# Attention heads of a mixed transformer kernel: differential and grouped heads alternating unit by unit, memory heads alternating in pairs

## The chip, the cores and the metric

One core of a Trainium2 chip runs the whole program. The metric is the device time of one execution in microseconds (us), the median of several runs. TensorE is called PE, VectorE DVE, ScalarE ACT, GpSimd POOL, and SyncE SP.

## The reference

A batch of 512 tokens of width 1024 goes through two attention layers and then two blocks of feed-forward, state-space (S5) and convolution mixers. Only the attention layers matter here. Each projects the normed input to queries, keys, values and gates of three kinds of heads of width 64:

```python
# 6 differential heads, two 32-wide score maps each
p = softmax(q1 @ k1.T * 32**-0.5) - lam * softmax(q2 @ k2.T * 32**-0.5)
oa = rms_norm(p @ v, subln) * (1 - lambda_init) * silu(dgate)
# 6 grouped heads on 2 key/value heads, axial rotary positions
ob = (softmax(gq @ gk.T * 0.125) @ gv) * silu(ggate)
# 4 memory heads over 256 memory rows
om = (softmax(mq @ mk.T * 0.125) @ mv) * silu(mgate)
x = x + rms_norm(concatenate([oa, ob, om]) @ w_out, post_norm)
```

## The kernel before

The kernel is one program with an instruction stream for each engine, written out by hand; the order of each stream is the order of the Python loops that emit it, and semaphores join them. Matmuls that need full precision are made of three passes with a high and a low part of each operand.

A **unit** is one head times one tile of 128 queries; a layer has 16 heads x 4 tiles = 64 units, numbered u in the order of the list `UNITS` (L1331): differential heads 0 to 5 (units 0 to 23), grouped heads 6 to 11 (24 to 47), memory heads 12 to 15 (48 to 63). A unit goes through these steps:

- scores (PE, L1612 to L1614): three matmuls of 512 columns into one of four PSUM banks; a differential unit has two parts and so two banks. A memory unit has 256 columns.
- maxima (DVE, L1977), one reduction a part; exps (ACT, L1807), with the sum of each row.
- sums (DVE, L1992, L1995): the reciprocals. Then the scaling: for grouped and memory units on POOL (L1511); for differential units `scale_first` on ACT (L1796) and `combine` on DVE (L2003), which joins the two parts.
- transposes (PE, L1641): four blocks of 128x128 into bank 4 or 5, by the parity of u; `turned` copies them to the tile PT, on ACT (L1817) or, in odd differential units, on DVE (L1986).
- values (PE, L1653): for each half of a head (two units), matmuls of 256 columns into bank 6 or 7; `outputs` (DVE, L2014, L2017) takes a finished head from there.

All loops run over u with fixed lags. In its slot u PE emits scores(u), then values when unit u-6 ends a half head, then transposes(u-3). DVE's loop u emits maxima(u), combine(u-2), turned(u-4), sums(u-1), outputs. ACT's loop u emits turned(u-4), exps(u), scale_first(u-1). PT holds one head, so a copy waits for the values of the head before (semaphore pv).

Around them: `output_norms` (PE, three matmuls with the tile perm ahead of unit 48, L1622), `output_rms` (ACT) and `output_norm` (DVE, L2023, L2025) norm the differential outputs; `mix_high` (ACT, L1841) and `mix_low` (DVE, L2030) split the eight 128-row tiles of the gated output for the output projection, whose matmuls wait for them one by one in the order 0 to 7. `ahead(15)` and `low_w(15)` split a block of weights at units 50 and 51.

In the first layer, DVE also works out parameters of the S5 mixer (`par_input_dve`, L1452) between the weight split `low_w(14)` and `evict(11)` (L1883), the last eviction of the input projection, whose banks the first scores need; and ACT waits for them (semaphore frac) ahead of the last four gates.

Of the kernel before, what the change touches and what calls it, by code (L numbers as in the profile page):

```python
# [13 lines left out]
P = 128  # L14
# [81 lines left out]
def program(nc, io, stages=FULL):  # L96
    ctx = ExitStack()
    with ctx:
# [56 lines left out]
        PT = sb("PT", [P, 4, T], F32, ra)  # L155
# [56 lines left out]
        stats = sb("stats", [P, 4, 8], F32, rb)  # L212
# [100 lines left out]
        def col(name, k, n=0):  # L313
# [12 lines left out]
                         s=91, e=91, nb=64, p=24, pn=40, rsum=64, scaled=24, qh=14, ql=14, pt=64, pt_a=52, pt_d=12, pv=32, o=16, osq=3, orms=3, og=3,  # L326
# [56 lines left out]
        def pe_block256(pe, b, slot, j, mh, ml, n=T, arrive=None, rows=range(KD), middle=None):  # L383

            pe.wait_ge(l_done, b + 1)
            for o in range(2):
                if o and middle:
                    middle()
                acc = bank[2 * slot + o][:, 0:n]
                if not isinstance(j, int) or j + o >= 4:  # L390
                    pe.wait_ge(acc_read, j + o - 3)
                for k in range(KD):
                    if arrive is not None and o == 0:
                        pe.wait_ge(ss(*arrive), at(*arrive, k + 1))
                    mm = mm3(pe, acc, (slot, k * 256 + o * P), mh[:, k, 0:n], ml[:, rows[k], 0:n], k == 0, k == KD - 1)
                mm.then_inc(mm_done, 1)
# [601 lines left out]
        def out_pe(pe, s, b, j, arrive, mh=XH, ml=XL, rows=range(KD)):  # L998
            for i in range(2):
                pe_block256(pe, b + i, i, j + 2 * i, mh, ml, arrive=arrive if i == 0 else None, rows=rows)  # L1000
# [333 lines left out]
        DIFF_UNITS = sum(len(HEADS[h][0]) == 2 for h, t in UNITS)  # L1334
        NORM_U = 48
# [5 lines left out]
        MIX_AT = {53: 0, 54: 1, 55: 2, 56: 3, 57: 4, 58: 5, 66: 6}  # L1341
        SQUARE_AT = {33: 0, 35: 1, 37: 2}
# [5 lines left out]
        def by_dve(u):  # L1348

            return u < DIFF_UNITS and u % 2 == 1  # L1350

        def by_act_to(u):

            return sum(not by_dve(x) for x in range(u + 1))

        def by_dve_to(u):

            return sum(by_dve(x) for x in range(u + 1))
# [94 lines left out]
        def par_input_dve(dve, s):  # L1453
# [5 lines left out]
            stt(dve, NR, T0, -2.0, NR, ALU.mult, ALU.add)  # L1459
            tt(dve, SN, SN, MAG, ALU.mult)  # L1460
# [4 lines left out]
            dve.drain()  # L1465
            tt(dve, FR, NR, AR, ALU.mult)
# [27 lines left out]
        def attn_pool(pool, s):  # L1494
# [12 lines left out]
            for u in range(DIFF_UNITS, len(UNITS)):  # L1507
# [3 lines left out]
                pool.tensor_tensor(e, e, stats[:, 3, m % 8:m % 8 + 1].to_broadcast([P, nk * P]), ALU.mult)\  # L1511
# [3 lines left out]
        def attn_pe(pe, s):  # L1515
# [82 lines left out]
            def scores(u):  # L1598
                h, t = UNITS[u]
                if t == 0:  # L1600
                    pe.wait_ge(ss(s, "ql"), at(s, "ql", 6 if h < 6 else 11 if h < 12 else 14))
# [23 lines left out]
            def wait_turned(eng, u):  # L1625

                if by_dve_to(u):
                    eng.wait_ge(ss(s, "pt_d"), at(s, "pt_d", by_dve_to(u)))
                if by_act_to(u):
                    eng.wait_ge(ss(s, "pt_a"), at(s, "pt_a", by_act_to(u)))  # L1630
# [14 lines left out]
            def values(h, half):  # L1645
                _, v, nk, _ = HEADS[h]
                wait_turned(pe, 4 * h + 2 * half + 1)
# [4 lines left out]
                for c in range(nk):  # L1652
                    mm = pe.matmul(out, v(c), PT[:, c, cols], start=(c == 0), stop=(c == nk - 1))  # L1653
                mm.then_inc(ss(s, "pv"), 1)

            for u in range(len(UNITS) + LAG_V):
# [4 lines left out]
                if u >= LAG_V and (u - LAG_V) % 2 == 1:  # L1661
# [4 lines left out]
            out_pe(pe, s, b0 + 14, j0 + 28, (s, "mixl"), PRr, PRr, GATES)  # L1666

        def attn_act(act, s):
# [117 lines left out]
            if s == stages[0]:  # L1786
                act.wait_ge(ss(s, "frac"), 1)
# [4 lines left out]
            def scale_first(u):  # L1792
# [3 lines left out]
                act.activation(e, e, ACT.Copy, scale=stats[:, 3, m % 8:m % 8 + 1]).then_inc(ss(s, "scaled"), 1)  # L1796

            def exps(u):
# [6 lines left out]
                for i in range(len(parts)):  # L1805
                    m = SCORE0[u] + i
                    act.activation(E[:, m % SLOTS, 0:nk * P], bank[score(u, i) % 4][:, 0:nk * P], ACT.Exp,  # L1807
                                   bias=stats[:, 1, m % 8:m % 8 + 1],
                                   accum_out=stats[:, 2, m % 8:m % 8 + 1]).then_inc(ss(s, "e"), 1)

            def turned(u):
# [3 lines left out]
                if h >= 1:  # L1815
                    act.wait_ge(ss(s, "pv"), at(s, "pv", 2 * h - 1 + t // 2))
                act.activation(PT[:, 0:nk, t * P:(t + 1) * P],  # L1817
# [3 lines left out]
            def output_square(n):  # L1821
                act.wait_ge(ss(s, "o"), at(s, "o", 6))
# [13 lines left out]
            def mix_high(k):  # L1836
                if k < 3:
                    act.wait_ge(ss(s, "og"), at(s, "og", k + 1))
                else:
                    act.wait_ge(ss(s, "o"), at(s, "o", 2 * k + 2))  # L1840
                act.activation(rest(k), PR[:, GATES[k], :], ACT.Copy).then_inc(ss(s, "mixh"), 1)  # L1841

            for u in range(n_u + LAG_S):
                if u >= LAG_S and not by_dve(u - LAG_S):
# [9 lines left out]
                if 1 <= u <= DIFF_UNITS:  # L1854
# [6 lines left out]
        def attn_dve(dve, s):  # L1861
# [105 lines left out]
            if s == stages[0]:  # L1967
                par_input_dve(dve, s)
            evict(11)

            def maxima(u):
                h, t = UNITS[u]
                parts, _, nk, _ = HEADS[h]
                for i in range(len(parts)):
                    c = (SCORE0[u] + i) % 8
# [5 lines left out]
            def turned(u):  # L1981
                h, t = UNITS[u]
                dve.wait_ge(ss(s, "pt"), at(s, "pt", u + 1))
                if h >= 1:
                    dve.wait_ge(ss(s, "pv"), at(s, "pv", 2 * h - 1 + t // 2))
                dve.tensor_copy(PT[:, :, t * P:(t + 1) * P],  # L1986
                                bank[4 + u % 2][:, :].rearrange("p (c n) -> p c n", c=4)).then_inc(ss(s, "pt_d"), 1)

            def sums(u):
                n, c = len(HEADS[UNITS[u][0]][0]), SCORE0[u] % 8  # L1990
# [8 lines left out]
            def combine(u):  # L1999

                m = SCORE0[u]
                dve.wait_ge(ss(s, "scaled"), at(s, "scaled", u + 1))
# [612 lines left out]
```

## Time and profile before

| | us |
|---|---|
| median of 3 runs (2976.31 to 2979.71) | 2977.48 |
| the profiled execution | 2967.97 |
| its span, first to last instruction | 2966.2 |
| PE busy (13748 matmuls) | 2786.2 (94%) |
| DVE busy | 1532.0 (52%) |
| ACT busy | 1117.0 (38%) |
| POOL busy | 540.9 (18%) |

The heads of the two attention layers run from 214.28 to 379.54 us and from 610.42 to 771.40 us of the span. The mean granted clock of PE over the span is 0.953 of 2.4 GHz. Busy shares are averages over stages with different limits, and a PE that is shown busy needn't be at its pace, since matmuls overlap; starts of successive steps tell its pace.

### The profile page before, as it was taken

How to read it: one execution, taken by the hardware profiler on the slowest of the kernel's cores; microseconds unless marked ns; L12 is line 12 of the kernel's file. 1: busy time of each engine (PE TensorE's matmuls, PEld its weight loads, DVE VectorE, ACT ScalarE, POOL GpSimd, SP SyncE). 2: the span in 40 equal slices, each digit the busy share in tenths (PEclk: the TensorE clock that was granted, in tenths of full speed). 3: DMA queues.
4: the chain of work that ended last, by engine and by line, in shares of the span. 5: the costliest groups of instructions: out<-in, count | busy, mean ns of one | idle time of the engine just before them, and what ended most of it. 6: DMA issues, size and time to landing. Idle time of an engine off the chain costs nothing.

```text
span 2966.2 us, 36130 instructions
## 1 busy us (share of the span) xinstructions
PE 2786.2 (94%) x13748; PEld 2287.6 (77%) x13748; DVE 1532.0 (52%) x2170; ACT 1117.0 (38%) x1860; POOL 540.9 (18%) x463
## 2 busy tenths in 40 slices
PE   6999999999999999988799999999999996999998
PEld 5766688766788888887588888888888884888887
DVE  4478454674564532756354442454433897544423
ACT  3247643376443322322333222332222566432222
POOL 1020420113268500144020000100000212200000
PEclk8998999989999999977799999999999997999999
DMA  4320023200144323522213223322333110133232
GB/s 134 100 71 1 15 73 100 71 29 1 43 103 150 114 85 100 152 63 61 87 62 99 85 90 89 105 80 91 95 88 88 58 56 29 57 99 95 81 97 68
DMA packets 292396, 234.77 MB, mean 79 GB/s; under 512 B 43683, under 2 KB 286060, under 8 KB 291756
## 3 DMA queue, kind: packets, MB, share of 16 engines
q1 hardware_dynamic: 289180, 219.49, 24.4%
q10 hardware_dynamic: 2016, 7.46, 0.8%
q0 software_dynamic: 1072, 6.10, 0.5%
q8 instruction: 82, 1.34, 0.2%
q14 instruction: 46, 0.38, 0.0%
HBM read 220.83 MB, written 12.19 MB: 79 GB/s over the span
## 4 chain that ended last, share of the span: by engine, by line
PE 79%; DVE 8%; issue 4%; ACT 4%; POOLq 2%; DVEq 1%; POOL 1%; SPq 0%; DMA 0%; ACTq 0%
PE bank L379 23%; PE bank L381 23%; PE bank L380 23%; PE bank L1653 3%; DVE WL L365 2%; PE bank L1641 1%; ACT WH L360 1%; PE bank L1612 1%; DVE stats L1977 1%; DVE CV L1135 1%; POOLq L2432 1%; POOLq L2430 1%; DVE XL L439 1%; DVEq L1994 1%; PE bank L1613 1%
## 5 line engine op out<-in xcount | busy, mean ns | idle before, releaser
L379 PE MATMUL bank<-XH,WH 128*128 128x512 f32 (+1 forms) x2496 | 942.7, 378 | 65.3 <-DVE WL L365 24.4
L381 PE MATMUL bank<-XH,WL 128*128 128x512 f32 (+1 forms) x2496 | 926.1, 371 | 0.0
L380 PE MATMUL bank<-XL,WH 128*128 128x512 f32 (+1 forms) x2496 | 923.5, 370 | 0.0
L365 DVE TENSOR_TENSOR WL<-raw,WH 128x2048 fp32r<-128x2048 f32 (+1 forms) x212 | 447.6, 2112 | 564.7 <-ACT WH L360 564.4
L379 PEld LDWEIGHTS bank<-XH,WH 128*128 128x128 f32 x2496 | 481.4, 193 | 157.5 <-DVE WL L365 35.6
L360 ACT ACTIVATE WH<-raw 128x2048 fp32r<-128x2048 f32 (+1 forms) x212 | 370.0, 1746 | 536.1 <-PE bank L381 536.1
L380 PEld LDWEIGHTS bank<-XL,WH 128*128 128x128 f32 x2496 | 482.0, 193 | 87.9 <-issue 3.3
L381 PEld LDWEIGHTS bank<-XH,WL 128*128 128x128 f32 x2496 | 481.3, 193 | 87.4
L379 PE MATMUL bank<-HH,WH 128*128 128x512 f32 (+1 forms) x792 | 295.1, 373 | 0.0
L381 PE MATMUL bank<-HH,WL 128*128 128x512 f32 (+1 forms) x792 | 293.0, 370 | 0.0
L380 PE MATMUL bank<-HL,WH 128*128 128x512 f32 (+1 forms) x792 | 291.4, 368 | 0.0
L985 POOL TENSOR_TENSOR ssq<-ssq,sq 128x512 f32<-128x512 f32 x24 | 30.9, 1288 | 1192.3 <-ACT sq L896 1192.3
L853 ACT ACTIVATE HH<-work 128x512 f32 (+1 forms) x88 | 55.7, 633 | 358.6 <-DVE work L939 358.0
L381 PEld LDWEIGHTS bank<-HH,WL 128*128 128x128 f32 x792 | 148.9, 188 | 29.2
L380 PEld LDWEIGHTS bank<-HL,WH 128*128 128x128 f32 x792 | 148.8, 188 | 28.4
L379 PEld LDWEIGHTS bank<-HH,WH 128*128 128x128 f32 x792 | 148.6, 188 | 27.1
L849 ACT ACTIVATE work<-work 128x512 f32<-128x512 f32 x88 | 55.2, 632 | 267.1 <-DVE work L932 267.1
L1977 DVE TENSOR_REDUCE stats<-bank 128x1 f32<-128x512 f32 (+1 forms) x176 | 108.0, 636 | 83.6 <-PE bank L1614 82.4
L937 DVE TENSOR_TENSOR work<-bank,rstd 128x512 f32<-128x512 f32 x88 | 60.8, 691 | 173.2 <-PE bank L381 168.8
L932 DVE TENSOR_TENSOR work<-bank,rstd 128x512 f32<-128x512 f32 x88 | 60.1, 687 | 161.8 <-PE bank L381 152.4
L1807 ACT ACTIVATE E<-bank,stats 128x512 f32<-128x512 f32 (+1 forms) x176 | 113.1, 646 | 58.1 <-DVE stats L1977 57.8
L1511 POOL TENSOR_TENSOR E<-E,stats 128x512 f32<-128x512 f32 (+1 forms) x80 | 75.9, 949 | 260.9 <-DVE stats L1992 260.5
(389 smaller groups left out, 3637.7 us busy)
## 6 DMA issues: line engine op xcount, KB each, us to landing
raw<-in_ffn_w_dram SPq DMA_DIRECT2D x88, 1024.0 KB, 5.3
raw<-in_ffn_w_dram SPq DMA_DIRECT2D x64, 704.0 KB, 4.6
raw<-in_w_in_dram SPq DMA_DIRECT2D x24, 1024.0 KB, 5.2
raw<-in_w_out_dram SPq DMA_DIRECT2D x8, 1024.0 KB, 5.1
raw<-in_cv_w_in_dram SPq DMA_DIRECT2D x8, 1024.0 KB, 5.5
cs_scr<-CSA ACTq DMA_DIRECT2D x8, 520.0 KB, 3.1
raw<-in_w_mem_kv_dram SPq DMA_DIRECT2D x4, 1024.0 KB, 5.4
raw<-in_s_w_in_dram SPq DMA_DIRECT2D x4, 1024.0 KB, 7.3
```

The costliest lines, as they stand in the source:

```text
L360: act.activation(WH[:, slot, 0:n * P], raw[:, slot, 0:n * P], ACT.Copy).then_inc(h_done, 1)
L365: dve.tensor_tensor(WL[:, slot, 0:n * P], raw[:, slot, 0:n * P], WH[:, slot, 0:n * P].bitcast(F32), ALU.subtract).then_inc(l_done, 1)
L379: pe.matmul(out, WH[:, slot, c:c + P], h, start=start, stop=False)
L380: pe.matmul(out, WH[:, slot, c:c + P], l, start=False, stop=False)
L381: return pe.matmul(out, WL[:, slot, c:c + P], h, start=False, stop=stop)
L853: act.activation(HH[:, bass.ds(2 * i + o, 1), :], work1[:, o, :], ACT.Copy).then_inc(ss(s, "hh"), 1)
L932: dve.tensor_tensor(work1[:, o, :], bank[o][:, :], rstd[:, :], ALU.mult).then_inc(acc_read, 1)
L937: dve.tensor_tensor(work1[:, o, :], bank[2 + o][:, :], rstd[:, :], ALU.mult).then_inc(acc_read, 1)
L1511: pool.tensor_tensor(e, e, stats[:, 3, m % 8:m % 8 + 1].to_broadcast([P, nk * P]), ALU.mult)\
L1653: mm = pe.matmul(out, v(c), PT[:, c, cols], start=(c == 0), stop=(c == nk - 1))
L1807: act.activation(E[:, m % SLOTS, 0:nk * P], bank[score(u, i) % 4][:, 0:nk * P], ACT.Exp, bias=stats[:, 1, m % 8:m % 8 + 1], accum_out=stat ...
L1977: ins = dve.tensor_reduce(stats[:, 1, c:c + 1], bank[score(u, i) % 4][:, 0:nk * P], AX, ALU.max, negate=True)
```

## The change

The list of units is reordered. Differential head n and grouped head n+6 form a pair, and their units alternate: even units below 48 are differential, odd ones grouped. Memory heads 12 and 13, then 14 and 15, alternate likewise in units 48 to 63. Heads are now counted by their place in this order, and `HEAD_IDS` gives the old number. PT holds two heads. DVE makes the copies (`turned`) of all differential units, ACT those of all others. The half heads of a pair end in neighbouring units, so values come in slots 4k and 4k+1. The norms of the differential outputs move from unit 48 to unit 56, the mixes to other units, and the output projection takes its tiles in the order of `MIX_ORDER`. In the first layer the parameter steps move from ahead of the last eviction into DVE's loops 12, 22 and 32, and ACT's wait for them is dropped. The lags 3, 4 and 6 stay.

```diff
-        PT = sb("PT", [P, 4, T], F32, ra)
+        PT = sb("PT", [P, 2, 4, T], F32, ra)
...
-        HEADS = [head(h) for h in range(NHEAD)]
-
-        UNITS = [(h, t) for h in range(NHEAD) for t in range(4)]
+        HEAD_IDS = [h for n in range(6) for h in (n, n + 6)] + list(range(12, NHEAD))
+        HEADS = [head(h) for h in HEAD_IDS]
+
+        UNITS = [(2 * q + i, t) for q in range(NHEAD // 2) for t in range(4) for i in range(2)]
...
-        NORM_U = 48
+        NORM_U = 56
...
-        MIX_AT = {53: 0, 54: 1, 55: 2, 56: 3, 57: 4, 58: 5, 66: 6}
-        SQUARE_AT = {33: 0, 35: 1, 37: 2}
+        MIX_ORDER = (3, 4, 5, 0, 1, 2, 6, 7)
+        MIX_AT = {26: 3, 42: 4, 55: 5, 61: 0, 62: 1, 63: 2, 66: 6}
+        SQUARE_AT = {48: 0, 50: 1, 54: 2}
...
+        def is_diff(u):
+            return HEAD_IDS[UNITS[u][0]] < 6
...
             def transposes(u):
                 h, t = UNITS[u]
-                if u < DIFF_UNITS:
-                    pe.wait_ge(ss(s, "p"), at(s, "p", u + 1))
+                if is_diff(u):
+                    pe.wait_ge(ss(s, "p"), at(s, "p", diff_to(u)))
                 else:
-                    pe.wait_ge(ss(s, "pn"), at(s, "pn", u + 1 - DIFF_UNITS))
+                    pe.wait_ge(ss(s, "pn"), at(s, "pn", u + 1 - diff_to(u)))
                 if u >= 2:
                     wait_turned(pe, u - 2)
...
-                if u >= LAG_V and (u - LAG_V) % 2 == 1:
+                if u >= LAG_V and UNITS[u - LAG_V][1] % 2 == 1:
                     values(UNITS[u - LAG_V][0], UNITS[u - LAG_V][1] // 2)
...
-            if s == stages[0]:
-                act.wait_ge(ss(s, "frac"), 1)
             for n in range(4, 8):
                 silu(n)
...
             low_w(14)
-            if s == stages[0]:
-                par_input_dve(dve, s)
             evict(11)
...
             def turned(u):
                 h, t = UNITS[u]
                 dve.wait_ge(ss(s, "pt"), at(s, "pt", u + 1))
-                if h >= 1:
-                    dve.wait_ge(ss(s, "pv"), at(s, "pv", 2 * h - 1 + t // 2))
-                dve.tensor_copy(PT[:, :, t * P:(t + 1) * P],
+                if h >= 2:
+                    dve.wait_ge(ss(s, "pv"), at(s, "pv", values_to(h - 2, t // 2)))
+                dve.tensor_copy(PT[:, h % 2, :, t * P:(t + 1) * P],
...
             for u in range(len(UNITS) + LAG_V + 1):
                 if u < len(UNITS):
                     maxima(u)
+                if s == stages[0] and u == 12:
+                    par_input_dve(dve, s)
+                if s == stages[0] and u == 22:
+                    par_scale_dve(dve, s)
+                if s == stages[0] and u == 32:
+                    par_ratio_dve(dve, s)
                 if u == 51:
                     low_w(15)
-                if 2 <= u < DIFF_UNITS + 2:
+                if 2 <= u < len(UNITS) + 2 and is_diff(u - 2):
                     combine(u - 2)
-                if LAG_S <= u < len(UNITS) + LAG_S and by_dve(u - LAG_S):
+                if LAG_S <= u < len(UNITS) + LAG_S and is_diff(u - LAG_S):
                     turned(u - LAG_S)
                 if 1 <= u <= len(UNITS):
                     sums(u - 1)
```

## Rows read from the trace of the kernel before

**Rows 1.** The page's chain that ended last, share of the span by engine.

```profile
PE 79%; DVE 8%; issue 4%; ACT 4%; POOLq 2%; DVEq 1%; POOL 1%; SPq 0%; DMA 0%; ACTq 0%
```

**Rows 2.** Stretches of the heads: length, busy us (instructions) by engine, clock, DMA.

```profile
214.28:247.20 32.92, 26.12 (x105) 16.97 (x104) 26.49 (x66) 23.21 (x53) 0.00 (x0) 0.64 0.10 33
...
348.10:379.54 31.44, 28.78 (x149) 21.38 (x149) 23.14 (x52) 23.75 (x66) 14.41 (x17) 1.00 0.11 34
610.42:636.71 26.29, 24.34 (x105) 16.16 (x104) 21.73 (x47) 21.56 (x50) 0.00 (x0) 0.68 0.00 1
636.71:675.00 38.29, 35.16 (x197) 24.59 (x196) 36.10 (x80) 32.76 (x77) 0.00 (x0) 0.96 0.00 1
675.00:737.12 62.12, 61.01 (x272) 41.92 (x271) 27.28 (x65) 36.92 (x82) 23.92 (x23) 0.97 0.00 1
737.12:771.40 34.28, 31.89 (x149) 23.14 (x149) 23.39 (x52) 24.23 (x66) 13.65 (x17) 0.90 0.10 32
```

**Rows 3.** In order of time, PE, grouped stage: start us, us, operation, count.

```profile
319.57 1.99 PE L1653 MATMUL bank<-PT,Vg 128*128 128x256 f32 x8
321.40 0.60 PE L1641 MATMUL bank<-ident,E 128*128 128x128 f32 x4
321.93 0.49 PE L1612 MATMUL bank<-roper 64*128 64x512 f32 x1
...
322.82 0.66 PE L1641 MATMUL bank<-ident,E 128*128 128x128 f32 x4
323.41 0.49 PE L1612 MATMUL bank<-roper 64*128 64x512 f32 x1
```

**Rows 4.** In order of time: DVE's chain ahead of a transpose; a grouped maximum.

```profile
274.49 1.27 DVE L1977 TENSOR_REDUCE stats<-bank 128x1 f32<-128x512 f32 x2
275.69 0.73 DVE L2003 SCALAR_TENSOR_TENSOR E<-E,stats 128x512 f32<-128x512 f32 x1
276.35 0.68 DVE L1986 COPY PT<-bank 128x512 f32<-128x512 f32 x1
...
277.12 0.63 PE L1641 MATMUL bank<-ident,E 128*128 128x128 f32 x4 [0.85 <-DVE E L2003]
...
322.93 0.69 DVE L1977 TENSOR_REDUCE stats<-bank 128x1 f32<-128x512 f32 x1 [2.48 <-PE bank L1614]
```

**Rows 5.** Three stretches as in Rows 2, and two PE steps.

```profile
251.99:255.40 3.41, 2.22 (x16) 1.41 (x16) 3.33 (x8) 2.48 (x7) 0.00 (x0) 1.00 0.00 0
255.41:258.82 3.41, 3.41 (x11) 2.29 (x8) 3.33 (x8) 3.25 (x9) 0.00 (x0) 0.50 0.00 0
...
753.76:760.58 6.82, 6.82 (x21) 4.40 (x20) 4.70 (x13) 5.07 (x17) 2.58 (x3) 0.50 0.01 2
...
254.29 0.63 PE L1641 MATMUL bank<-ident,E 128*128 128x128 f32 x4 [1.19 <-DVE E L2003]
...
289.50 3.68 PE L1653 MATMUL bank<-PT,Vd 128*128 128x256 f32 x8
```

**Rows 6.** In order of time, start of the first layer's heads.

```profile
215.61 0.23 DVE L1383 TENSOR_TENSOR smt<-smt,par 128x64 f32<-128x64 f32 x1
...
217.44 0.23 DVE L1383 TENSOR_TENSOR par<-smt,smr 128x64 f32<-128x64 f32 x1
...
220.42 0.79 PE L1612 MATMUL bank<-PRr 32*128 32x512 f32 x1 [5.17 <-DVE PR L1883]
```

**Rows 7.** In order of time, norms and the first memory units.

```profile
345.43 1.88 PE L1622 MATMUL bank<-sq,perm 128*128 128x512 f32 x4
...
348.10 0.38 PE L1612 MATMUL bank<-work2r,work1r 64*128 64x256 f32 x1
...
352.26 0.45 ACT L1807 ACTIVATE E<-bank,stats 128x256 f32<-128x256 f32 x1
...
354.45 0.73 DVE L2023 SCALAR_TENSOR_TENSOR sq<-PR,headg,sq 128x512 f32<-128x512 f32 x1
...
356.13 0.41 DVE L1977 TENSOR_REDUCE stats<-bank 128x1 f32<-128x256 f32 x1
```

More of the change, by code:

```diff
@@ L381, in mm3, with pe_block256 @@
             return pe.matmul(out, WL[:, slot, c:c + P], h, start=False, stop=stop)
-        def pe_block256(pe, b, slot, j, mh, ml, n=T, arrive=None, rows=range(KD), middle=None):
+        def pe_block256(pe, b, slot, j, mh, ml, n=T, arrive=None, rows=range(KD), middle=None, order=range(KD)):
             pe.wait_ge(l_done, b + 1)
@@ L391, in pe_block256 @@
                     pe.wait_ge(acc_read, j + o - 3)
-                for k in range(KD):
+                for n_k, k in enumerate(order):
                     if arrive is not None and o == 0:
-                        pe.wait_ge(ss(*arrive), at(*arrive, k + 1))
-                    mm = mm3(pe, acc, (slot, k * 256 + o * P), mh[:, k, 0:n], ml[:, rows[k], 0:n], k == 0, k == KD - 1)
+                        pe.wait_ge(ss(*arrive), at(*arrive, n_k + 1))
+                    mm = mm3(pe, acc, (slot, k * 256 + o * P), mh[:, k, 0:n], ml[:, rows[k], 0:n], n_k == 0,
+                             n_k == KD - 1)
                 mm.then_inc(mm_done, 1)
@@ L996, in out_sp, with out_pe @@
                 load_block(sp, b + i, i % 2, raw3(i % 2, KD), w3[:, :, i * 256:(i + 1) * 256])
-        def out_pe(pe, s, b, j, arrive, mh=XH, ml=XL, rows=range(KD)):
+        def out_pe(pe, s, b, j, arrive, mh=XH, ml=XL, rows=range(KD), order=range(KD)):
             for i in range(2):
-                pe_block256(pe, b + i, i, j + 2 * i, mh, ml, arrive=arrive if i == 0 else None, rows=rows)
+                pe_block256(pe, b + i, i, j + 2 * i, mh, ml, arrive=arrive if i == 0 else None, rows=rows,
+                            order=order)
             for h in range(2):
@@ L1340, in program, with col_of, diff_to, values_to @@
         SLOTS = 8
-        MIX_AT = {53: 0, 54: 1, 55: 2, 56: 3, 57: 4, 58: 5, 66: 6}
-        SQUARE_AT = {33: 0, 35: 1, 37: 2}
+        MIX_ORDER = (3, 4, 5, 0, 1, 2, 6, 7)
+        MIX_AT = {26: 3, 42: 4, 55: 5, 61: 0, 62: 1, 63: 2, 66: 6}
+        SQUARE_AT = {48: 0, 50: 1, 54: 2}
+        def col_of(u, i=0):
+            return 2 * (u % 8) + i
+        def is_diff(u):
+            return HEAD_IDS[UNITS[u][0]] < 6
+        def diff_to(u):
+            return sum(is_diff(x) for x in range(u + 1))
+        def values_to(h, half):
+            return VALUES_OF.index((h, half)) + 1
         def score(u, i):
             return SCORE0[u] + i + (3 if u >= NORM_U else 0)
[L1348 to L1358, printed above, removed]
+        def turned_by_act(u):
+            return u + 1 - diff_to(u)
         def ms_buf(n):
@@ L1506, in attn_pool @@
                 pool.tensor_tensor(low, x, high.bitcast(F32), ALU.subtract).then_inc(ss(s, "ql"), 1)
-            for u in range(DIFF_UNITS, len(UNITS)):
+            for u in range(len(UNITS)):
+                if is_diff(u):
+                    continue
                 m, nk = SCORE0[u], HEADS[UNITS[u][0]][2]
@@ L1652, in values @@
                 for c in range(nk):
-                    mm = pe.matmul(out, v(c), PT[:, c, cols], start=(c == 0), stop=(c == nk - 1))
+                    mm = pe.matmul(out, v(c), PT[:, h % 2, c, cols], start=(c == 0), stop=(c == nk - 1))
                 mm.then_inc(ss(s, "pv"), 1)
```

67 lines of the change are left out of this document (36 added, 31 removed).

## The prediction

> **What bounds the kernel now.** Start with the page's chain that ended last: TensorE (PE) holds 79% of it, VectorE (DVE) 8% [rows 1]. So a change pays only where PE waits or runs at its lower clock. Next, the table of stretches over the two attention layers, cut at the first score matmul of units 0, 10, 24, 48 and at the first output-projection matmul [rows 2]. A unit is one head times 128 queries. It shows four things. (1) The first layer's fill takes 32.92 us, the second's 26.29, both with a mean clock under 0.7. (2) In the differential stage DVE is busy 36.10 of 38.29 us for 14 units, 2.73 us a unit. (3) In the grouped stage PE is busy 61.01 of 62.12 while DVE has 27.28. (4) The memory stage takes 31.44 and 34.28; the longer one has clock 0.90.
>
> PE's own pace is read from its time-ordered rows in the grouped stage [rows 3]: values to transposes 1.83, transposes to scores 0.53, scores to transposes 0.89, transposes to scores 0.59, and scores to values as scores to transposes, 0.88. That is 4.72 for two units, 2.36 a unit. A differential unit costs PE the same: its two score parts sit on different rows and their six matmuls overlap.
>
> **The pairing, first by throughput.** DVE's busy time is 36.10/14 = 2.58 a differential unit and 27.28/24 = 1.14 a grouped one; alternating, 1.86 on average, under PE's 2.36. ACT has 32.76/14 = 2.34 and 36.92/24 = 1.54, mean 1.94. So no engine but PE is full, and what the second layer now pays above PE's pace goes: 38.29 - 14 x 2.36 = 5.3 in the differential stage, and 62.12 - 24 x 2.36 - 2.7 = 2.8 in the grouped one, where 2.7 is the three norm matmuls (345.43 to 348.10) [rows 2, 3, 7]. Together 8.1 a layer.
>
> **Then by order, which decides.** The loop over u issues scores(u), then values if unit u-6 ends a half head, then transposes(u-3). Before, every second slot has values, so one value step lies in every two slots. After, the half heads of a pair end together: slots 4k and 4k+1 have values, 4k+2 and 4k+3 have none. Even units are differential. In slot 4k+3 PE comes to transposes(4k), and these need combine(4k) and, for their bank, the copy turned(4k-2). All differential copies now are DVE's, and both stand in DVE's loop 4k+2 behind maxima(4k+2), which waits for scores(4k+2). Between those scores and those transposes PE has only transposes(4k-1) and scores(4k+3): 0.89 + 0.59 + 0.89 = 2.36 us. DVE's chain is longer [rows 3, 4]: scores to the first maximum 1.00 (321.93 to 322.93), two maxima 1.20 (274.49 to 275.69), combine 0.66 (to 276.35), copy 0.68, and 0.09 until the transposes start (277.12): 3.63. PE waits 1.27 us, once in four units. DVE being idle elsewhere does not help, since the chain starts at the scores. In slots 4k and 4k+1 a value step of 1.83 covers the same chain. The waits come at k = 2 to 11, ten a layer: 12.7 us. So the pairs run at 9.44 + 1.27 = 10.7 us per four units, as the differential stage alone does (38.29/14 x 4 = 10.9), and the grouped half loses its 9.44.
>
> A case at the edge: the GpSimd scaling of grouped units starts after the reciprocal behind the copy and ends before the next combine, so I take nothing for the two running together; no row shows them together, and if they met, the combine could be longer or not at all: 0 to 0.3 each, up to 6 us in all.
>
> **The parameter steps of the first layer.** PE's second unit waited 5.17 us for the eviction that stood behind them [rows 6]; ACT's wait for them goes too. What is late next is what the second layer shows: first exponentials behind their table load. So the fill becomes 26.29: -6.6. The steps come back in loops 12, 22 and 32. Loops 12 and 32 are of the form 4k, where PE has two value steps on the way to the next transposes, 0.88 + 1.83 + 0.53 + 0.88 + 1.83 = 5.95 us against a chain of 3.63, so 2.3 is free, and the groups (four and eight steps of about 0.3) fit. Loop 22 is of the form 4k+2: the group there, 215.61 to 217.44, adds its 1.83 to that wait [rows 6]. Net -4.8.
>
> **Norms and mixes in the memory stage.** The three norm matmuls move from unit 48 to 56, the same 2.7 us. After them the first exponential of a memory unit ends 4.6 us behind its scores (348.10 to 352.26 + 0.45), and three output norms take DVE 1.68 each (354.45 to 356.13) [rows 7]. Before, grouped transposes and two value steps of 1.83 lay under this; after, only memory steps, about half as long. I walk it to 2.4 us more a layer; bounds 0 (the tail has slack) and 5 (each of the three norms shows in full). Three mixes move to loops 26, 42 and 55, where ACT and DVE have room: nothing; without that room they would cost about 0.7 each. The output projection takes them in arrival order: nothing, since the last mix is last as before. The weight split at units 50 and 51 keeps its place, and no DMA or queue is reordered.
>
> **The clock.** In the differential stage the granted clock was 1.00 while PE waited 1.19 us for a transpose, and 0.50 in the next 3.41 us (1.2 GHz in place of 2.4) [rows 5]. Eight such waits of 0.6 us or more stand there at full clock, in both layers (254.29, 266.45, 277.12, 288.06, 643.47, 654.40, 659.81, 677.08; the first is shown); four of them, 254.29, 288.06, 659.81 and 677.08, had such a fall right behind. At the lower clock a value step takes 3.68 in place of 1.99, so a fall of 3.41 costs about 1.7 where PE is the pace. The new waits are longer (1.27), and the stretch without a value step around them is 0.53 + 0.89 + 0.59 + 0.89 + 1.27 + 0.56 + 0.89 = 5.6 us, against some 4.0 before. I take a fall behind three quarters of the 20 waits: 15 x 1.7 = 25.5 us. Bounds: none extra, 0; and one of 6.8 us behind each, as at 753.76 [rows 5], 20 x 3.4 = 68.
> The Trainium skill (TensorE: Matmul & The Clock Gate, A second HAM failure mode: psum-queue depth-cycling) says that frequent short idle spells between matmul groups make the clock swing between its two levels; the falls in the trace agree, and by it the upper half of these bounds is nearer.
>
> **The sum.** Per layer -8.1 + 12.7 + 2.4 = +7.0. First layer: +7.0 - 4.8 = +2.2. Second: its memory stage held a 6.8 us fall, 34.28 - 31.44 = 2.8, which I count among the falls to come and take out here: +4.2. Both: +6.4, with the falls +32. The profiled execution took 2967.97 (span 2966.2); it would become 3000. The median shown is 2977.48, 9.5 above that execution; I add the change to the median: **3009 us**, slower by 1.1%.
>
> **Rivals.**
> - *The waits come, the clock holds.* For it: in the grouped stage and behind four of the eight waits it held. Against: longer stretches without value steps. +6.4: 2984, at the edge of no change.
> - *The regimes level out and no wait shows* (faster). One mechanism: the copies and combines reach PE in time in slot 4k+3, because the scores before run early. It decides from a chain of 2.36 us instead of 3.63. For it: DVE would be busy only 1.86 of 2.36 a unit. Against: the chain is fixed by rows and begins with PE's own scores. Without the waits (-25.4) and their falls: 6.4 - 25.4 = -19, 2958. The Trainium skill (Perfetto Trace Analysis, Optimization Strategy) says that where the most contended engine changes over time, interleaving the regimes may help; this is that outcome, and the stage table agrees that the bound engine changes.
> - *Each wait brings a long fall.* +6.4 + 68: 3052. For it: at the lower clock the steps without values double, and the fall at 753.76 lasted 6.8. Against: all falls in the differential stage past the fill were of 3.4.
> - *The first layer's fill isn't shortened* (the change not doing what it says): another release of PE's first units is as late. +6.6 on the forecast, 3016.
>
> **How the numbers follow.** Chances: forecast 0.50, clock holds 0.18, levelled 0.14, long falls 0.14, fill 0.04. The range goes from the clock holding, (2984, less 4.8 for the memory stage and 6 for what a measurement can't tell, 2973), to midway between forecast and long falls with the 6 us of the combine (about 3040). It leaves out most of the levelled case and the top of the long falls. A measurement here tells about 0.2%, 6 us. Faster: the levelled case but for a tenth, 0.13. Same: the clock holding, with its sum near the bound, and the rest of the levelled one, 0.18. Slower: 0.69.
>
> **What would show it.** In the trace after: transposes of every fourth unit with about 1.3 us idle before, released by DVE's copy; ten a layer; pairs at 10.7 us per four units at full clock; a granted clock well under 0.95 between units 10 and 48; the first layer's second unit within 1 us of its first. Transposes without idle would make it wrong on the side of faster; a clock near 1.00 in that stretch would leave +6.

## The result and the profile after

The changed kernel takes 3014.45 us (median of 4 runs, 3007.69 to 3018.85), the kernel before 2977.35 beside it. The ratio is 1.0122, with an interval of 1.0097 to 1.0146: slower by 1.2%. The profiled execution took 3007.69 (span 3005.9; before, 2967.97 and 2966.2), so the comparisons of rows below add up to 39.7 us. In what follows, *before* and *after* name the two kernels and their profiles, and a *fall* is a stretch in which the granted clock is 1.2 in place of 2.4 GHz (0.50 in the tables).

The table of stretches of after, cut at the same places as [rows 2] but for unit 24 (first score matmul of units 0, 10 and 48 of each layer, first output-projection matmul; the columns are start:end, length, busy us with instruction counts of PE, PE's weight loads, DVE, ACT, POOL, then granted clock and DMA):

```profile
213.39:241.14 27.75, 26.09 (x91) 16.15 (x90) 17.41 (x39) 18.15 (x41) 4.16 (x4) 0.63 0.11 38
241.14:358.06 116.92, 102.62 (x468) 70.77 (x468) 78.40 (x179) 63.13 (x151) 19.26 (x19) 0.87 0.00 1
358.06:399.49 41.43, 39.11 (x164) 28.31 (x163) 24.48 (x56) 27.90 (x71) 13.22 (x18) 0.84 0.08 26
629.56:657.11 27.55, 26.48 (x91) 16.39 (x90) 16.75 (x37) 17.54 (x40) 4.16 (x4) 0.63 0.00 1
657.11:770.54 113.43, 101.01 (x469) 69.83 (x468) 74.54 (x162) 63.04 (x151) 19.27 (x19) 0.88 0.00 1
770.54:809.48 38.94, 36.14 (x163) 25.89 (x163) 24.48 (x56) 27.68 (x71) 13.22 (x18) 0.91 0.08 28
```

The stretches from unit 10 to unit 48 of before, each in one row:

```profile
247.20:348.10 100.90, 96.09 (x468) 66.35 (x467) 63.36 (x144) 69.61 (x159) 23.91 (x23) 0.97 0.00 1
636.71:737.12 100.41, 96.17 (x468) 66.51 (x467) 63.37 (x144) 69.68 (x159) 23.92 (x23) 0.97 0.00 1
```

Against these and [rows 2]: the fills went from 32.92 and 26.29 to 27.75 and 27.55. Units 10 to 48 (the middle stretches) went from 100.90 and 100.41 to 116.92 and 113.43. The memory stages went from 31.44 and 34.28 to 41.43 and 38.94, but 4.5 us of that is moved work: the norm matmuls (2.7, [rows 7]) and one value step more behind unit 48 (1.83, [rows 3]). With this put back the middle stretches lost 20.5 and 17.5 us and the memory stages 5.5 and 0.1. The sum, -5.2 + 1.3 + 20.5 + 17.5 + 5.5 + 0.1, is the whole 39.7. Ahead of, between and behind the two layers' heads the profiles differ by -0.9, -0.8 and +1.6 us, which cancel.

The list of PE's waits in the second layer's middle stretch has a single row (line, releaser: us in total, times, longest). There are ten waits, all at a transpose, all released by DVE's copy; the first layer has ten as well:

```profile
PE bank L1661 <- DVE PT L2002: 12.4, 10, 1.3
```

One of them in order of time (start us, us, engine, line, operation, count, idle before and its releaser):

```profile
667.87 0.50 PE L1632 MATMUL bank<-PRr 32*128 32x512 f32 x2
...
668.87 1.29 DVE L1993 TENSOR_REDUCE stats<-bank 128x1 f32<-128x512 f32 x2 [1.61 <-PE bank L1634]
...
670.08 0.74 DVE L2019 SCALAR_TENSOR_TENSOR E<-E,stats 128x512 f32<-128x512 f32 x1
...
670.74 0.68 DVE L2002 COPY PT<-bank 128x512 f32<-128x512 f32 x1
...
671.57 0.63 PE L1661 MATMUL bank<-ident,E 128*128 128x128 f32 x4 [1.25 <-DVE PT L2002]
```

Read downwards, this is the chain of [rows 4] with the same durations: scores, two maxima 1.00 us later, combine, copy, transpose. The bracket on the maxima shows DVE idle for 1.61 us before them: DVE isn't short of time, it is waiting for the scores.

The clock, in three stretches of the second layer (columns as above):

```profile
690.90:694.30 3.40, 2.63 (x16) 1.41 (x14) 2.22 (x4) 0.94 (x4) 0.00 (x0) 1.00 0.00 0
694.30:701.10 6.80, 6.32 (x19) 4.45 (x20) 4.79 (x11) 3.87 (x10) 1.97 (x2) 0.50 0.00 0
701.10:706.00 4.90, 4.90 (x28) 3.48 (x27) 1.16 (x4) 1.99 (x4) 0.11 (x1) 1.00 0.01 2
```

This fall begins inside a wait (the transposes at 694.78 come after 1.25 us idle). Between units 10 and 48 there are eleven such falls, six in the first layer and five in the second: five of 3.4 us and six of 6.8, 58 us at 1.2 GHz in all. All six of the longer ones begin inside a wait, all five of the shorter ones 1.0 to 1.8 us behind the end of one.

### The profile page after: what moved, and what is told of

The parts are those of the page before. It is cut to its first block, busy times and chain, and to the rows that moved or that the text cites. A ratio compares the mean times of both kernels' runs of the same rounds, so it can differ in the third digit from the quotient of the medians.

```text
span 3005.9 us, 36083 instructions
## 1 busy us (share of the span) xinstructions
PE 2812.5 (94%) x13748; PEld 2303.3 (77%) x13748; DVE 1547.7 (51%) x2194; ACT 1103.5 (37%) x1836; POOL 538.6 (18%) x463
## 4 chain that ended last, share of the span: by engine, by line
PE 81%; DVE 7%; issue 4%; ACT 3%; POOLq 2%; POOL 1%; DVEq 1%; SPq 0%; DMA 0%; ACTq 0%
PE bank L379 22%; PE bank L380 22%; PE bank L381 22%; PE bank L1673 4%; PE bank L1661 2%; DVE WL L365 2%; PE bank L1632 2%; ACT WH L360 1%; PE bank L1634 1%; PE bank L1633 1%; DVE XL L440 1%; DVE CV L1137 1%; POOLq L2455 1%; POOLq L2453 1%; DVEq L539 1%
```

## Experiments

Each experiment starts from the changed kernel unless it says otherwise. Eleven runs of the kernel before, taken beside some of them, lie between 2962.03 and 2979.42 us, so where an experiment has a single run its time alone doesn't tell a few us, and the rows decide. "Part of 48 units" is the time from the first score to the first memory score; in after it is 144.67 us in the first layer and 140.98 in the second.

**The order of the value steps.** The value steps of the odd unit of a pair are put one slot later, so that every second slot has one, as before the change:

```diff
+        def value_slot(u):
+            return u + LAG_V + u % 2
+        VALUES_AT = {value_slot(u): u for u, (h, t) in enumerate(UNITS) if t % 2 == 1}
...
-                if u >= LAG_V and UNITS[u - LAG_V][1] % 2 == 1:
-                    values(UNITS[u - LAG_V][0], UNITS[u - LAG_V][1] // 2)
+                if u in VALUES_AT:
+                    values(UNITS[VALUES_AT[u]][0], UNITS[VALUES_AT[u]][1] // 2)
...
```

(DVE's `outputs` of these heads come a loop later with them.)

> The values of the grouped and odd memory heads come one slot later, so that every second slot of PE has a value step, as before the change; nothing else moves. Theory (order): the 1.25 us waits of PE come from DVE's chain scores, maxima, combine, copy, which has no value step beside it in slots 4k+2 and 4k+3; with one there the chain (3.63) is shorter than PE's work (4.14), so the waits go, the falls of the clock that follow them go too, and units 10 to 48 take about 88 us in each layer in place of 116.9 and 113.4. Both layers together 54 us less than the changed kernel: about 2960, faster than before the change. Rival (pairing): alternating the two kinds of head costs PE or DVE more than their steps say, the waits only show it; then the waits move to other slots and the stretch stays above 105 us, the time above 2995.

Measured: 2966.03 us (median of 6 runs), ratio to before 0.9964, interval 0.9952 to 0.9977. The second layer (fill, units 10 to 48, memory stage):

```profile
611.95:638.43 26.48, 24.48 (x83) 14.79 (x82) 16.16 (x35) 16.08 (x37) 4.16 (x4) 0.61 0.00 1
638.43:728.55 90.12, 90.12 (x476) 63.32 (x475) 74.78 (x164) 64.28 (x154) 19.72 (x19) 1.00 0.00 1
728.55:768.31 39.76, 37.52 (x163) 26.86 (x163) 24.01 (x57) 27.80 (x70) 13.25 (x18) 0.87 0.09 27
```

In the middle stretch PE is busy for all of its 90.12 us, at full clock. The prediction's pace of 2.36 us a unit makes 38 x 2.36 = 89.7. The stretch has 19 value steps, as before the change; after has 18 there and one more in the fill, so it is the 48 units together that compare with after: 116.61 us against 140.98. So the pairing alone costs nothing in this stretch; the loss was the place of the value steps. That one edit turns 1.2% slower into 0.4% faster. The first layer keeps three waits of 0.62, 1.62 and 1.78 us, at the three groups of parameter steps, and a fall of 3.4 us at each; see below.

**A shorter chain in two ways.** First, the combine moved to DVE's loop before, ahead of the maxima (and the copy too):

```diff
+                if LAG_S <= u < len(UNITS) + LAG_S and is_diff(u - LAG_S):
+                    turned(u - LAG_S)
...
-                if 2 <= u < len(UNITS) + 2 and is_diff(u - 2):
+                if 2 <= u < len(UNITS) + 2 and is_diff(u - 2) and u % 4 == 0:
                     combine(u - 2)
-                if LAG_S <= u < len(UNITS) + LAG_S and is_diff(u - LAG_S):
-                    turned(u - LAG_S)
...
+                if 1 <= u <= len(UNITS) and is_diff(u - 1) and u % 4 == 1:
+                    combine(u - 1)
```

> The place of the values stays as in the changed kernel; on DVE the copy goes ahead of the maxima in its loop, and the combine of units 4k goes to the end of loop 4k+1, so that the transposes of slot 4k+3 no longer stand behind the maxima of unit 4k+2. Theory (order): no wait in slot 4k+3, units 10 to 48 in 88 to 93 us a layer, time near 2962. This also parts two causes of the falls: if they come from the waits, there is none in this stretch; if they come from the stretch without a value step (4.35 us here without the wait, against 5.6), a few stay and the stretch takes 95 to 105 us. Rival (pairing): no gain, above 2995.

Measured (one run): 2974.03 us. The second layer has no idle of 0.5 us or more at a transpose and no fall in its middle stretch, yet its 48 units take 122.76 us, 6.2 more than with the value steps spread (116.61). The rows tell where it went:

```profile
694.40 0.49 PE L1632 MATMUL bank<-ssqr,PRr 32*128 32x512 f32 x1
...
695.75 0.50 PE L1632 MATMUL bank<-ssqr,PRr 32*128 32x512 f32 x1 [0.40 <-ACT E L1825]
```

The second score part of a differential unit now waits for ACT's exponential to free its bank. The two parts, which otherwise run together (`x2` in one 0.50 us row of after, 667.87 above), then run one after the other. So the chain behind the scores left DVE and came back through ACT. That exponential in turn waits for DVE's maxima, which now stand behind the combine and the copy. In the second layer's middle stretch the parts of nine of the 19 differential units start 0.34 to 1.36 us apart, 6.4 us in all, where those of the others start together; with the value steps spread all 19 do. That makes up the 6.2 us. (The first layer keeps two falls of 3.4 us.) The expected 2962 us missed this.

Second, the copy alone moved ahead of the maxima, the combine left behind them:

```diff
+                if LAG_S <= u < len(UNITS) + LAG_S and is_diff(u - LAG_S):
+                    turned(u - LAG_S)
                 if u < len(UNITS):
                     maxima(u)
...
-                if LAG_S <= u < len(UNITS) + LAG_S and is_diff(u - LAG_S):
-                    turned(u - LAG_S)
```

> On DVE only the copy goes ahead of the maxima; the combine stays behind them. It measures one link of the chain. Theory: the chain loses the copy's 0.68 and ends with the combine instead, so the wait in slot 4k+3 becomes 1.25 - 0.6 = 0.6 to 0.65 us, twenty times; fewer falls; time between 2975 and 3002. Rival: the combine waits for ACT's scaling and not for DVE's maxima, then the wait stays at 1.25 and the time at 3014.

Measured (one run): 2974.49 us. The wait list of the second layer:

```profile
PE bank L1661 <- DVE E L2019: 5.6, 10, 0.6
```

Still ten waits, each of 0.54 to 0.56 in place of 1.25 us: 0.69 less, which is the copy's 0.68. The releaser in the row changed from the copy (`PT`) to the combine (`E`). So this piece of the chain counts as the prediction added it; the other pieces were not taken out one by one. Of falls only one was left in both middle stretches.

**The clock apart from the waits.** In every fourth slot two spare matmuls on data already there are put in front of the waiting transposes; they write to a bank that is not read before it is written again:

```diff
+                if 11 <= u < 48 and u % 4 == 3:
+                    pe.wait_ge(ss(s, "o"), at(s, "o", 2 * ((u - 11) // 8) + (u - 11) % 8 // 4))
+                    for n in range(2):
+                        pe.matmul(bank[6][:, 256:512], ident[:, :], Vm[:, n, :], start=(n == 0), stop=(n == 1))
                 if LAG_T <= u < len(UNITS) + LAG_T:
                     transposes(u - LAG_T)
```

> Two matmuls of 128x256 whose result nobody reads are added on PE in each slot 4k+3 from 11 to 47, ahead of the transposes that wait; they last about 1.0 us and end before the wait does. All else as in the changed kernel. It parts the price of the falls from that of the waits. Theory: the falls come from PE's waiting, so with PE at work the clock stays at 1.00 between units 10 and 48, the transposes still start no earlier after their scores than before, and the stretch takes 100 us in the second layer and 102 in the first (in place of 113.4 and 116.9): about 28 us less, near 2986. Rival: the falls have another cause (the rate of score and transpose steps alone, or the input projection's heat), they stay, and the time stays at 3010 to 3018.

Measured (one run): 2982.86 us. One slot, and the second layer's middle stretch:

```profile
666.44 1.13 PE L1686 MATMUL bank<-Vm,ident 128*128 128x256 f32 x4
667.76 0.63 PE L1661 MATMUL bank<-ident,E 128*128 128x128 f32 x4 [0.19 <-DVE PT L2006]
...
642.52:743.73 101.21, 99.31 (x508) 68.53 (x507) 74.34 (x162) 62.49 (x151) 19.27 (x19) 1.00 0.00 1
```

The transposes come as late as before (10.77 us apart in both kernels: 667.76 and 678.53 here, 660.80 and 671.57 in after), but the clock is 1.00 throughout, and the first layer's middle stretch has no fall either. The parts of 48 units go to 130.77 and 128.98: the falls cost 13.9 and 12.0 us, 25.9 together. Of the 24.4 us that the spread value steps bring in the second layer (140.98 to 116.61), 12.0 are thus falls, and the other 12.4 are as much as the ten waits (12.4 in the list above). That PE does useless work in a wait and the kernel becomes 25 us faster (span 2981.1 against 3005.9) shows that the falls are a cost of their own.

**The parameter steps.** They are put back where the kernel before has them:

```diff
             low_w(14)
+            if s == stages[0]:
+                par_input_dve(dve, s)
+                par_scale_dve(dve, s)
+                par_ratio_dve(dve, s)
             evict(11)
...
             ahead(14)
+            if s == stages[0]:
+                act.wait_ge(ss(s, "frac"), 1)
```

> This is the changed kernel with the small-table steps put back to where the kernel before has them (VectorE ahead of the last tile's eviction, and ScalarE's wait for their end ahead of the last four gates). By the prediction's step the first layer's fill is 6.6 us longer (27.75 to about 34.4 us from the first score to unit 10) and the wait of 3.08 us at 283.6 us falls to the 1.25 us of the other nine: +6.6 - 1.8 = +4.8 us, 3008 to 3013 us beside the profiled 3007.7 of the changed kernel. Rival (the fill is set by something else, such as the values that now start a slot later): fill stays 27.5 to 28.5 us and the time falls by 2 us, about 3006 us.

Measured (one run): 3016.01 us, above the 3008 to 3013 expected, and inside the spread of the changed kernel's own runs. By the rows the heads of both layers take 4.4 us longer than in after (3.6 of it in the first layer's 48 units), near the +4.8 of the expectation; the other 3.9 of the 8.3 us between the spans lie outside the heads. The first layer's fill, and its second unit:

```profile
214.72:248.86 34.14, 28.23 (x90) 17.34 (x89) 21.56 (x56) 19.12 (x43) 4.16 (x4) 0.60 0.10 31
...
220.96 0.76 PE L1632 MATMUL bank<-roper 64*128 64x512 f32 x1 [5.28 <-DVE PR L1903]
```

The fill is 34.14 us (34.4 expected, 27.75 in after), the 5.17 us of [rows 6] are there again as 5.28, and all ten waits of this layer are 1.25. So moving the steps gives 6.4 us in the fill and takes 1.8 at loop 22. The memory stages have the same code as in after, but in this run no fall begins in them; only the end of one from the stretch before, 5.4 us, reaches into each. The list of PE's waits in the first layer's then shows three transposes behind ACT, of 2.06, 1.38 and 0.44 us:

```profile
362.96:403.30 40.34, 35.90 (x164) 25.73 (x163) 24.04 (x56) 27.60 (x70) 12.84 (x18) 0.93 0.08 27
...
PE bank L1661 <- ACT PT L1837: 3.9, 3, 2.1
```

On top of the spread value steps, the 17 operations are then set one at the end of every second loop from 11 to 43 instead of in three groups:

```diff
-                if s == stages[0] and u == 12:
-                    par_input_dve(dve, s)
...
+                if s == stages[0] and 11 <= u < 45 and u % 2 == 1:
+                    par_step_dve(dve, s, (u - 11) // 2)
```

> This is e1_values_alternate with the 17 operations of the three moved steps on small tables spread out, one at the end of every second loop from 11 to 43 instead of 4, 5 and 8 together in loops 12, 22 and 32. In e1 the first layer's 48 units take 125.51 us and the second's, which has no such steps, 116.61; the first has waits of 0.62, 1.62 and 1.78 us at the three places and a low of 3.4 us behind each. Theory (a bunch of them, 0.2 to 0.6 us each, holds up the maxima behind it on VectorE by more than the slack of one slot, a single one doesn't): the three waits and lows go, the first layer's 48 units take 117 to 118 us, in all about 2958 us. Rival (VectorE has no slack in any slot, so that spread steps cost as much as bunched ones, 17 x 0.3 = 5 us): the 48 units take 122 to 125 us, in all 2963 to 2966 us.

Measured (one run): 2958.15 us. The first layer's 48 units take 116.45 instead of 125.51 us, as long as the second's, and the three waits and their falls are gone. Groups of 1.2 to 2.2 us delay DVE's work behind them by more than a slot's slack; single operations don't.

**The memory stage.** On top of the spread value steps, the closing exponentials of the norms go between those of the units, one each:

```diff
                 if u < n_u:
                     exps(u)
+                if NORM_U <= u < NORM_U + 3:
+                    output_root(u - NORM_U)
```

> This is e1_values_alternate with one more edit: on ScalarE the three closing Exp of the output norms no longer stand together ahead of the exponentials of unit 56, but one each behind the exponentials of units 56, 57 and 58. In e1 TensorE waits 1.91 us at the first transpose after the norms in both layers, and lows of 13.7 and 10.2 us at 1.2 GHz begin within 1 us behind it. Theory (that wait is the three Exp, 1.15 + 0.61 = 1.76 us, standing ahead of unit 56's exponentials, and the lows come from it): the wait falls to about 0.15 us, the lows go, and the memory stage goes from 40.74/39.76 us to about 33 (1.76 us and half of the lows less), in all 2966 - 2 x 1.76 - 0.5 x 23.9 = about 2950 us. Rival (the lows come from the slow stretch of small work there and not from the wait): only the waits go, about 2962 us. Rival (the wait is for the Ln of the norms, which hold three of the four score banks): nothing changes, 2966 us.

Measured (one run): 2956.16 us. In order of time, ACT and PE behind the norms, then the second layer's memory stage:

```profile
742.93 0.47 ACT L1830 ACTIVATE E<-bank,stats 128x256 f32<-128x256 f32 x1
743.40 0.62 ACT L1858 ACTIVATE sq<-sq 128x512 f32<-128x512 f32 x1
744.43 0.41 PE L1666 MATMUL bank<-ident,E 128*128 128x128 f32 x2 [0.87 <-POOL E L1536]
752.63 0.41 PE L1666 MATMUL bank<-ident,E 128*128 128x128 f32 x2 [1.37 <-ACT PT L1840]
...
721.47:758.25 36.78, 33.28 (x164) 23.79 (x163) 24.39 (x57) 27.67 (x70) 12.88 (x18) 1.00 0.09 30
```

The wait fell from 1.91 to 0.87 us, and new ones of 1.37 and 0.97 came later; PE's idle time in the stage rose from 2.24 us (39.76 - 37.52) to 3.50. The falls of 13.7 and 10.2 us are gone, and the stage is 36.78 us in both layers (40.74 and 39.76 before the edit). The expected 33 us was too low mainly since it left out the new waits. So what the edit gained here is the time of the falls.

In the other experiment the mix in loop 55 goes to loop 59, behind the norms, again on top of the spread value steps:

```diff
-        MIX_AT = {26: 3, 42: 4, 55: 5, 61: 0, 62: 1, 63: 2, 66: 6}
+        MIX_AT = {26: 3, 42: 4, 59: 5, 61: 0, 62: 1, 63: 2, 66: 6}
```

> This is e1_values_alternate with one mix moved on ScalarE and VectorE from loop 55 to loop 59, behind the norms instead of directly ahead of them. In e1 its 0.63 us stand directly ahead of the table load of the norms (744.64, the load at 745.56), and TensorE waits 1.91 us at the first transpose after the norms. Theory (the norms' chain on ScalarE sets that wait, and the prediction was wrong to cost this mix at nothing): norms and the exponentials behind them come about 0.65 us earlier, the wait falls to 1.2 to 1.3 us, and the memory stage is 0.6 us shorter, more if a low goes. Rival (the mix fills a time in which ScalarE waits for the norm matmuls anyway): the wait stays at 1.9 us.

Measured (one run): 2961.86 us. The wait went from 1.91 to 1.05, one of 1.97 came at 752.11, and the stages took 37.55 and 37.56 us, with one fall of 3.4 us left in the first layer's:

```profile
743.31 0.41 PE L1666 MATMUL bank<-ident,E 128*128 128x128 f32 x2 [1.05 <-ACT PT L1840]
752.11 0.41 PE L1666 MATMUL bank<-ident,E 128*128 128x128 f32 x2 [1.97 <-ACT PT L1840]
```

Both edits point to ACT's chain at the norms as what sets the wait. Both moved part of it to a later place. No run fills the wait in this stage with work, as was done above, so that the falls here come from the wait is argued.

**All together.** The two edits (norms, parameter steps) on the spread value steps:

> Both edits on e1_values_alternate: the three closing Exp of the norms put between the exponentials of units 56 to 58, and the 17 small-table operations spread over loops 11 to 43. Theory: the two gains add, 2966 - 8 - 16 = about 2942 us, 0.988 of the kernel before. Rival (only waits go and the lows stay): about 2955 us, 0.9925.

Measured: 2951.15 us (median of 6 runs), ratio 0.9926, interval 0.9906 to 0.9947. The 48 units take 116.66 and 116.05 us, the memory stages 36.77 each, all without a fall behind the fill. It is 9 us above the expectation, since the memory stages gave 4.0 and 3.0 us instead of 8 each.

With the moved mix as well:

> This is e7_both with the same mix moved from loop 55 to 59. Theory: its wait of 0.87 us at the first transpose after the norms falls to about 0.25 us, the one of 1.38 us eight us behind it stays, the memory stage goes from 36.77 to about 36.1 us, in all about 2950 us, which the times can't tell from e7_both (2951), only the rows can. Rival (the mix then holds up the exponentials of unit 60 in the same stage): memory stage 36.8 us or more.

Measured: 2946.67 us (median of 4 runs), ratio 0.9906, interval 0.9879 to 0.9933; the times don't tell it from the version without the mix. The first wait after the norms fell to about 0.3 us, and the later one grew from 1.38 to 1.97 us. The memory stages are 36.51 and 36.71 (the second with a fall of 3.4 us), between the theory's 36.1 and the rival's 36.8 and nearer the rival: most of the moved mix is paid back in the same stage.

## Why the prediction was right, point by point

**It was right in sign, size and main mechanism**: 3009 forecast, 3014.45 measured; +32 forecast and +39.7 measured between the profiled executions. By its steps:

- *The pairing by throughput (-8.1 a layer)*: right. With waits and falls away the second layer's units 10 to 48 take 90.12 us. That stretch has the 19 value steps of before, but no norms, so the step says 100.41 - 2.7 - 8.1 = 89.6.
- *The order of slots (+1.27, ten a layer)*: right. Ten waits of 1.24 to 1.26 us, a period of 10.77 us (10.7 forecast). The spread value steps show the cause, and in the copy-first run the wait is shorter by just the copy.
- *GpSimd scaling beside the combine (0 to 0.3 each)*: nothing. None of the 48 combines of after has a POOL operation beside it, and they take 0.74 us where [rows 4] have 0.73. What a meeting would cost stays open.
- *The parameter steps (-6.6 and +1.83)*: the wait at loop 22 is 3.08 us, 1.83 more than the other nine. These are its rows; the four table operations and the reciprocal stand between the maxima and the combine:

```profile
280.33 0.21 DVE L1395 TENSOR_TENSOR smt<-smt,par 128x64 f32<-128x64 f32 x1
...
281.52 0.55 DVE L1479 RECIPROCAL smt<-smt 128x64 f32<-128x64 f32 x1
282.15 0.75 DVE L2019 SCALAR_TENSOR_TENSOR E<-E,stats 128x512 f32<-128x512 f32 x1
...
283.64 0.63 PE L1661 MATMUL bank<-ident,E 128*128 128x128 f32 x4 [3.08 <-DVE PT L2002]
```

  The groups at loops 12 and 32 cost nothing there, as forecast. Once the value steps were spread they did (0.62 and 1.78 us): the cover of 2.3 us that the step named was the pair of value steps.
- *The fill (26.29 in both layers)*: mis-sized by 1.3 to 1.5 us; it is 27.75 and 27.55. The values start one slot later (unit 8 in place of 7), and the low at 1.2 GHz lasts 20.5 us in the second layer's fill, where it was 17.1. That the one comes from the other is argued, not tried, and the length of the low alone can hardly be it: with the parameter steps spread it is 17.1 us in the first layer and 20.5 in the second, and the fills differ by 0.2. The first layer's second unit comes 1.00 us behind its first (213.39 and 214.39), as the prediction asked. The rival of a fill that isn't shortened is out: 32.92 became 27.75, and 34.14 with the steps put back.
- *The clock (15 falls of 3.4, 25.5 us)*: the cost was right, its parts were not. There were fewer falls (11) but six of them lasted 6.8 us, and the run with filled waits puts their cost at 25.9; that the two errors cancelled is luck. The rival of a steady clock (2984) is near what that run took, 2982.86, but that is in part luck too: between the spans it stands 14.9 us above before, where the rival has +6.4, mostly for its memory stages of 41.25 and 41.41 us. The rival of a long fall behind each wait didn't come: six of twenty were long. The Trainium skill (TensorE: Matmul & The Clock Gate, A second HAM failure mode: psum-queue depth-cycling) says that short idle spells between groups of matmuls make the clock swing; after agrees, with eleven swings and no idle spell in the middle stretches above 1.26 us but the one of 3.08. What the prediction drew from it, that the upper half of its bounds of 0 to 68 us was nearer, did not hold: 25.9 lies in the lower half.
- *The memory stage (+2.4 a layer, and 2.8 taken out of the second)*: here the step failed. +5.5 and +0.1 came instead of +2.4 and -0.4, and not from DVE's three output norms. What was late is seen in order of time (the first two rows are before's, the others after's):

```profile
346.24 1.28 ACT L1830 ACT_TABLE_LOAD   x1
...
353.44 0.63 PE L1641 MATMUL bank<-ident,E 128*128 128x128 f32 x4 [0.69 <-ACT PT L1817]
...
785.63 1.88 PE L1642 MATMUL bank<-sq,perm 128*128 128x512 f32 x4
...
786.72 0.62 ACT L1859 ACTIVATE PRr<-PR 128x512 fp32r<-128x512 f32 x1
787.24 0.37 ACT L1835 ACTIVATE PT<-bank 128x256 f32<-128x256 f32 x1
787.62 1.28 ACT L1848 ACT_TABLE_LOAD   x1
...
788.30 0.38 PE L1632 MATMUL bank<-work2r,work1r 64*128 64x256 f32 x1
...
792.08 1.15 ACT L1852 ACTIVATE sq<-sq 128x512 f32<-128x512 f32 x2
793.13 0.61 ACT L1852 ACTIVATE ssq<-ssq 128x512 f32<-128x512 f32 x1
793.65 0.45 ACT L1825 ACTIVATE E<-bank,stats 128x256 f32<-128x256 f32 x1
...
794.61 0.41 PE L1661 MATMUL bank<-ident,E 128*128 128x128 f32 x2 [2.04 <-ACT PT L1835]
```

  The first exponential of a memory unit ends 5.8 us behind its scores (788.30 to 793.65 + 0.45), where [rows 7] have 4.6. From its table load (ACT_TABLE_LOAD) to that exponential ACT takes 6.0 us in both (787.62 to 793.65, and 346.24 to 352.26), but it starts 0.7 us ahead of the scores in place of 1.9, behind a mix (786.72) and a copy. PE waits 2.04 us, where 0.69 stood before. At full clock more waits follow, as in the run with the parameter steps put back: PE is idle there for 4.44 us of the first layer's stage (40.34 - 35.90), against 2.66 and 2.39 in before, +1.8 and +2.1, near the step's 2.4. But in after the clock falls behind the first wait, for 13.7 us in the first layer and 6.8 in the second; PE is then slow, and of the later waits only one of 0.48 is left. Its idle time, 2.32 and 2.80 us, is about that of before. PE's busy time, with the moved work put back, is 5.8 us above before's in the first layer, which has the fall of 13.7 where before had none, and 0.3 below in the second, where a fall of 6.8 stands in place of one of 6.8. So +5.5 and +0.1 are falls and not the step's wait; this is read from the rows. The edit of ACT's order agrees with it: PE's idle time rose, and the stage still became shorter as the falls went. The step priced the norms by DVE's rows, took ACT's chain to start as early as before and left out that a wait there could bring a fall; and it costed the mix in loop 55 at nothing, though moving it takes 0.86 us off that wait. The edit of ACT's order brings 4.0 us in the first layer and 3.0 in the second.
- *The rivals*: the levelled outcome (2958) needed the chain to fit into PE's way to the transposes. It doesn't, but spreading the value steps and the parameter steps makes it fit, and that run took 2958.15. That the figures agree to the microsecond is chance: between the spans that run is 9.8 us below before, not 19, and its memory stages take 39.25 and 40.67 us. So the advice of the Trainium skill (Perfetto Trace Analysis, Optimization Strategy), that interleaving regimes with different bound engines may help, holds here once the value steps are spread: 0.4% faster with that, 1.2% slower without.

## What to carry to other kernels

Before two kinds of work are interleaved, write down for each slot of the bounding engine what stands between its own output and the step that needs the answer, and compare that with the other engines' chain in queue order; mean busy shares (DVE 1.86 of 2.36 us a unit here) don't see it. Long steps that cover a chain must stay evenly spread: two side by side leave two slots bare. And a step that is moved to an engine with time to spare is priced by what stands next behind it in that engine's queue, not by that engine's load.

## What the runs showed of the hardware

- Waits of the same length don't have the same clock behind them. Twenty waits a kernel of 1.25 us went with eleven falls of 3.4 or 6.8 us in after (where one of the twenty was of 3.08) and with twelve where the parameter steps were put back; twenty of 0.55 us (one of 2.38) went with a single fall, at the long wait. Single waits of 0.62 (or 0.63), 1.62 and 1.78 us had 3.4 us each in two kernels; in the one with the mix moved, the first had none and the second 6.8.
- How long a fall lasted went with where it began. In the middle stretches of all twelve kernels, before among them, the sixteen falls of 6.8 us began inside a wait and the 22 of 3.4 us began 0.8 to 2.0 us behind the end of one. In the memory stages it was not so (falls of 3.4 us that began inside waits of 1.97 and 1.98).
- In the memory stage a wait of 1.91 to 2.07 us directly behind the norms stands in 14 layers of seven kernels. Twelve of them have 6.8 to 17.1 us at 1.2 GHz behind or at it, and two, both of one execution, have none behind it. With 0.87 us in the same place (four layers) there was none.
- Two score parts on different rows of the array run together (0.50 us for the first matmuls of both, 667.87 in after) when both banks are free, and one after the other (0.49 and 0.50, 1.35 us apart) when the second must wait 0.40 us.
